# A hybrid decoder block on one core: gate rows ahead of the rotary angles, four banks for the spread maxima, the attention mask after the memory heads

## The edit

- DVE computes the gate rows first. The rotary angles (`angles`) come in head 0 after the convolution and the masked maximum `nmd`; their sines on ACT come at the end of head 0, and the sign turn and the first step of the mask (`turn_signs`) follow head 0 on DVE.
- The gate columns (`ceT`) are copied between the second and the third of head 0's four convolution tiles, not after the fourth.
- The four spread matmuls write banks 2, 3, 6 and 7 and wait for no copy; before they shared banks 6 and 7.
- POOL builds the mask after the splits of all four memory heads, not after those of the first. The positions, angles and the mask's integer table move into the mask's memory.

```diff
@@ memory
+    rcos_at = masks.at
+    turned = Region(nc, keep.at + RING, rcos_at)
+    post, ang, m4 = turned.tensor(...)
-    post, ang, m4 = start.tensor(...)
@@ POOL
             for j in range(N_MEM):
                 rest(j, j % 4)
-            pool.wait_ge(w_split, N_MEM)
+            with pool.Fori(1, H) as h:
+                for j in range(N_MEM):
+                    rest(N_MEM * h + j, j % 4)
+            pool.wait_ge(w_split, N_MEM * H)
+            pool.wait_ge(sines_done, 1)
+            pool.wait_ge(m4_ready, 1)
             own.step(g.memset(amask[:, :, 0:T + P], 0.0))
...
-            pool.wait_ge(m4_ready, 1)
             table("amask", g.affine_select(out=m2, ...))
-            with pool.Fori(1, H) as h:
-                for j in range(N_MEM):
-                    rest(N_MEM * h + j, j % 4)
@@ TensorE, mem_gates
                 for h in range(H):
-                    if h >= 2:
-                        pe.wait_ge(nmb_ready, h - 1)
-                    mm(ps[:, 6 + h % 2, :], head_sel[:, h, :], gat[0:H, 1, :], start=True, stop=True).then_inc(nmb_mm, 1)
+                    mm(ps[:, (2, 3, 6, 7)[h], :], head_sel[:, h, :], gat[0:H, 1, :], start=True, stop=True).then_inc(nmb_mm, 1)
@@ ACT, ahead of the gates' Exp and Ln
-            sc.wait_ge(angle_ready, 2)
-            a(rcos[:], ang[:, 1, :], ACT.Sin).then_inc(sines_ready, 1)
-            a(rsin[:], ang[:, 2, :], ACT.Sin).then_inc(sines_ready, 1)
@@ ACT, mem_head
                 if first:
                     sc.wait_ge(gate_cols, 1)
                     a(expE[:], ceT[:, :, 32:32 + H], ACT.Exp).then_inc(gate_cols, 1)
-                    sc.wait_ge(sines_done, 1)
                     for n in range(H):
                         sc.wait_ge(nmb_mm, n + 1)
-                        nc.scalar.copy(nmb[:, n, :], ps[:, 6 + n % 2, :]).then_inc(nmb_ready, 1)
+                        nc.scalar.copy(nmb[:, n, :], ps[:, (2, 3, 6, 7)[n], :]).then_inc(nmb_ready, 1)
...
                 following(1)
+                if first:
+                    sc.wait_ge(angle_ready, 2)
+                    a(rcos[:], ang[:, 1, :], ACT.Sin).then_inc(sines_ready, 1)
+                    a(rsin[:], ang[:, 2, :], ACT.Sin).then_inc(sines_ready, 1)
@@ DVE, ahead of the gate rows (17 operations on 32 x 512)
-            dve.wait_ge(pos_in, DMA)
-            own.step(ts(ang[:, 0, :], post[:], fcol[0:ROT, 0:1], None, ALU.mult))
-            for n, (shift, offset) in ...:
-                (8 operations)
@@ DVE, behind the gate rows
-            dve.wait_ge(sines_ready, 2)
-            ts(rsin[:], rsin[:], fcol[0:ROT, 1:2], None, ALU.mult).then_inc(sines_done, 1)
-            dve.wait_ge(m4_made, 1)
-            own.step(ts(m4[:], m4[:], 3, None, ALU.bitwise_and))
-            ts(amask[:, :, T + P:SC], m4[:].unsqueeze(1).to_broadcast([P, NT, P]), NEG, None, ALU.mult).then_inc(m4_ready, 1)
@@ DVE, mem_head
                 for j in range(4):
+                    if first and j == 2:
+                        dve.wait_ge(gate_T, 1)
+                        v.tensor_copy(ceT[:].rearrange("p i c -> p (i c)"), ps[:, 5, 0:NT * 64]).then_inc(gate_cols, 1)
                     dve.wait_ge(proj_out, N_MEM * h + j + 1)
...
                 if first:
-                    dve.wait_ge(gate_T, 1)
-                    v.tensor_copy(ceT[:].rearrange("p i c -> p (i c)"), ps[:, 5, 0:NT * 64]).then_inc(gate_cols, 1)
                     dve.wait_ge(gate_cols, 2)
                     dve.wait_ge(nmb_ready, H)
...
                 tt(nmd[:]..., nmb[:, bass.ds(h, 1), :]..., cmask[:]..., ALU.add).then_inc(cols_ready, 1)
+                if first:
+                    angles()
@@ DVE, behind head 0
             mem_head(0, first=True)
+            turn_signs()
```

More of the change, by code:

```diff
@@ L228, in hybrid_block @@
     amask = masks.tensor("amask", [P, NT, SC])
+    rcos_at = masks.at
     rcos = masks.tensor("rcos", [ROT, T])
     rsin = masks.tensor("rsin", [ROT, T])
+    turned = Region(nc, keep.at + RING, rcos_at)
+    post = turned.tensor("post", [ROT, T], I32)
+    ang = turned.tensor("ang", [ROT, 3, T])
+    m4 = turned.tensor("m4", [P, P], I32)
     start = Region(nc, pre.at, mixed.end)
@@ L234, in hybrid_block @@
     frow = start.tensor("frow", [1, 2, P])
-    post = start.tensor("post", [ROT, T], I32)
-    ang = start.tensor("ang", [ROT, 3, T])
-    m4 = start.tensor("m4", [P, P], I32)
     wifh = start.tensor("wifh", [P, KD, 64], F32R)
@@ L1315, in _, with angles, turn_signs @@
             TOP = 3.1415925
-            dve.wait_ge(pos_in, DMA)
-            own.step(ts(ang[:, 0, :], post[:], fcol[0:ROT, 0:1], None, ALU.mult))
[L1318 to L1328, removed]
+            def angles():
+                dve.wait_ge(pos_in, DMA)
+                own.step(ts(ang[:, 0, :], post[:], fcol[0:ROT, 0:1], None, ALU.mult))
+                turns = rcos
+                for n, (shift, offset) in enumerate(((0.25, float(np.pi) / 2), (0.0, 0.0))):
+                    a1 = ang[:, n + 1, :]
+                    own.step(ts(turns[:], ang[:, 0, :], 1.0 / TWO_PI, shift, ALU.mult, ALU.add))
+                    own.step(ts(turns[:], turns[:], MAGIC, None, ALU.add))
+                    own.step(ts(turns[:], turns[:], MAGIC, None, ALU.subtract))
+                    own.step(stt(a1, turns[:], -C1, ang[:, 0, :], ALU.mult, ALU.add))
+                    own.step(stt(a1, turns[:], -C2, a1, ALU.mult, ALU.add))
+                    own.step(stt(a1, turns[:], -C3, a1, ALU.mult, ALU.add))
+                    own.step(ts(a1, a1, offset, TOP, ALU.add, ALU.min))
+                    ts(a1, a1, -TOP, None, ALU.max).then_inc(angle_ready, 1)
+            def turn_signs():
+                dve.wait_ge(sines_ready, 2)
+                ts(rsin[:], rsin[:], fcol[0:ROT, 1:2], None, ALU.mult).then_inc(sines_done, 1)
+                dve.wait_ge(m4_made, 1)
+                own.step(ts(m4[:], m4[:], 3, None, ALU.bitwise_and))
+                ts(amask[:, :, T + P:SC], m4[:].unsqueeze(1).to_broadcast([P, NT, P]), NEG, None, ALU.mult).then_inc(m4_ready, 1)
             R = slice(0, H)
@@ L1411, in mem_head @@
                         ALU.mult, ALU.mult).then_inc(mem_ready, 1)
-            own.begin(0, 36)
+            own.begin(0, 52)
             mem_head(0, first=True)
+            turn_signs()
             own.end(1)
```

## What the kernel has to compute

```python
xn   = rms_norm(h, g_mix)
proj = xn @ w_in                       # 3 x 1536 attention, 4 x 1024 mLSTM, 2 x 4 gates, 2 x 1024 branch gates
q, k = silu(causal_conv(mq | mk))      # 4 taps, per channel
i, f = mi + b_i, log_sigmoid(mf + b_f)
# per head: A[t, s] = (q_t . k_s / 16) * exp(b_t - b_s + i_s - m_t), s <= t, b = cumsum(f)
# m_t = the running maximum; h~ = (A @ v) / max(|rowsum A|, exp(-m_t)), layer norm, * sigmoid(mo)
# attention: 3 groups of 4 heads, the first 32 of 128 dims turned by cos/sin(position * freq), masked
h    = h + (sigmoid(ga) * (A @ w_A) + sigmoid(gm) * (M @ w_M)) @ w_o
out  = rms_norm(h + moe(rms_norm(h)))  # top 4 of 32 experts
```

## Baseline

| | |
|---|---|
| time, median of 3 | 2150.99 us (2149.54 to 2151.02) |
| span of the profiled execution | 2148.6 us |
| TensorE matmul busy | 2034.6 us (95%) |
| VectorE (DVE) busy | 1177.3 us (55%) |
| ScalarE (ACT) busy | 893.5 us (42%) |
| GpSimd (POOL) busy | 385.0 us (18%) |
| TensorE's share of the chain that ended last | 89% |

### Its profile

How to read it: one execution, slowest core, us unless ns; L and a number is a source line. 1 busy time by engine, 2 the same in 40 slices (tenths; PEclk the granted TensorE clock), 3 DMA queues, 4 the chain that set the end, 5 groups by cost and what they waited for, 6 DMA issues and landing times.

```text
span 2148.6 us, 24227 instructions
## 1 busy us (share of the span) xinstructions
PE 2034.6 (95%) x8333; PEld 1465.1 (68%) x8333; DVE 1177.3 (55%) x1233; ACT 893.5 (42%) x890; POOL 385.0 (18%) x385
## 2 busy tenths in 40 slices
PE   7799999999999959999999999999999999999991
PEld 5587787888788547667667667667667667667660
DVE  7255556454301247656656656646646646646634
ACT  5343422333422125545445445445445445445421
POOL 4333354333244011010010010010010010010000
PEclk9899999999999968999999999999999999999996
DMA  5122232222432526898889888888899889888845
GB/s 149 49 79 79 69 81 69 70 75 76 134 98 67 228 104 255 317 323 333 323 324 333 326 321 334 325 320 334 323 318 337 323 318 335 324 316 333 324 148 209
DMA packets 189158, 494.33 MB, mean 230 GB/s; under 512 B 16920, under 2 KB 115296, under 8 KB 155744
## 3 DMA queue, kind: packets, MB, share of 16 engines
q1 hardware_dynamic: 179072, 474.89, 62.7%
q0 software_dynamic: 9360, 16.80, 2.1%
q10 hardware_dynamic: 688, 2.13, 0.2%
HBM read 490.10 MB, written 20.97 MB: 238 GB/s over the span
## 4 chain that ended last, share of the span: by engine, by line
PE 89%; DVE 5%; issue 2%; ACT 1%; DMA 1%; POOL 0%; DVEq 0%; POOLq 0%; ACTq 0%; SPq 0%
PE ps L951 20%; PE ps L938 11%; PE ps L935 11%; PE ps L936 11%; PE ps L678 8%; PE ps L680 8%; PE ps L679 8%; PE ps L858 3%; PE ps L929 1%; PE ps L960 1%; DVE gt L1635 1%; PE ps L810 1%; PE ps L922 1%; PE ps L725 1%; PE ps L736 1%
## 5 line engine op out<-in xcount | busy, mean ns | idle before, releaser
L1629 DVE TENSOR_TENSOR gul<-guw,guh 128x2048 fp32r<-128x2048 f32 x256 | 583.4, 2290 | 418.0 <-ACT guh L1209 418.0
L1209 ACT CAST guh<-guw 128x2048 fp32r<-128x2048 f32 x256 | 488.6, 1910 | 243.4 <-PE ps L938 243.4
L951 PE MATMUL ps<-dnw,actT 128*128 128x512 f32 x1024 | 444.7, 592 | 0.0
L935 PE MATMUL ps<-guh,xTh 128*128 128x512 f32 x1024 | 410.3, 401 | 0.0
L936 PE MATMUL ps<-gul,xTh 128*128 128x512 f32 x1024 | 403.4, 394 | 0.0
L951 PEld LDWEIGHTS ps<-dnw,actT 128*128 128x128 f32 x1024 | 194.6, 190 | 234.2 <-issue 229.6
L532 POOL TENSOR_TENSOR split<-wraw,split 128x1024 fp32r<-128x1024 f32 (+1 forms) x100 | 242.0, 2426 | 416.5 <-ACT split L1014 415.9
L938 PE MATMUL ps<-guh,xTl 128*128 128x512 f32 x1024 | 279.2, 394 | 0.0
L678 PE MATMUL ps<-xh,split 128*128 128x512 f32 x672 | 269.6, 401 | 0.6 <-DVE attT L1459 0.6
L680 PE MATMUL ps<-xh,split 128*128 128x512 f32 x672 | 264.9, 394 | 0.0
L679 PE MATMUL ps<-xl,split 128*128 128x512 f32 x672 | 264.8, 394 | 0.0
(11 more groups left out here) (281 smaller groups left out, 1844.3 us busy)
## 6 DMA issues: line engine op xcount, KB each, us to landing
guw<-in_w_gate_up SPq DMA_DIRECT2D x256, 1024.0 KB, 6.7
dnw<-in_w_down SPq DMA_DIRECT2D x128, 1024.0 KB, 4.9
wraw<-in_w_in SPq DMA_DIRECT2D x84, 512.0 KB, 3.8
guw<-y_rows SPq DMA_DIRECT2D x4, 2048.0 KB, 15.7
hres<-in_x SPq DMA_DIRECT2D x8, 512.0 KB, 6.1
wraw<-in_w_mlstm_out SPq DMA_DIRECT2D x8, 512.0 KB, 3.7
wmix<-in_w_mix_out SPq DMA_DIRECT2D x8, 512.0 KB, 6.8
wraw<-in_w_attn_out SPq DMA_DIRECT2D x8, 256.0 KB, 2.8
```

What stands on the lines that cost most here:

```text
L935: mm(ps[:, GUB + n, :], xTh[:, k, :], guh[k % 4][:, cols], start=False, stop=False)
L951: last = mm(ps[:, DNB + n, :], actT[:, k, :], dnw[:, k, n * BANK:(n + 1) * BANK], start=False, stop=(k == KD - 1))
L1209: nc.scalar.copy(guh[k % 4][:], guw[:, k, :]).then_inc(gu_rounded, 1)
L1629: tt(gul[:, k, :], guw[:, k, :], guh[k % 4][:], ALU.subtract).then_inc(gu_split, 1)
```

## Timing with the edit

The edit saved 0.77% of the run time.

The changed kernel takes 2133.53 us (median of 4, 2131.42 to 2136.30) against 2150.81 us (median of 4) in the same runs: ratio 0.9923, 95% interval 0.9909 to 0.9937, 17.3 us less. Timed once more, in a later set, it takes 2134.49 us (median of 5) against 2150.18 us, ratio 0.993 (0.9916 to 0.9943), 15.7 us less. The profiled execution of the changed kernel has a span of 2134.5 us against 2148.6 us, 14.1 us less, and is the slowest of its four. Both intervals lie clear of 1: the kernel is faster by 0.6% to 0.9%.

What follows compares the result with a forecast made beforehand. TensorE was taken to bound the kernel, with back-to-back projection matmuls around one hole. 14.0 us for the hole and 2.3 for the clock make 16.3: 2150.99 - 16.3 + 0.3 = 2135.0 us, range 2132.0 to 2140.0.

Steps and rivals of the forecast that it cites:

- The hole: TensorE's wait among head 0's spread matmuls: with four banks tile 4 starts near 55.5 us instead of 69.56, 14.0 us less.
- The clock: Tile 4's first 12 matmuls: without idle time they run at 2.4 GHz, not 1.2 GHz, 2.3 us less.
- the way to a slower kernel: Four-row spreads drop the clock anyway, slow through tiles 4 to 8: 22.8 us more, 2157.8 us; chance of slower 0.02.
- What was moved: Angles (9 to 13 us of DVE), sines, sign turn and POOL's 7.5 us mask should stay hidden; 0.3 us allowed.
- the 3 us that were allowed: Head 1's convolution on DVE: sines and sign turn delay it by about 3 us.
- the 0.3 us added for it: Allowance on the total for the delay of head 1's convolution and for the moved mask on POOL.
- the loop of waits: Head 0's spreads: TensorE waits 12.30 us for ACT's bank copy, ACT for gate columns, DVE copies them after its convolution.

## Afterwards

### Why the prediction was right

**The main cause.** The time fell because TensorE no longer stands 12.30 us among the spread matmuls of head 0. It stood there for ACT to copy the first spread bank, and ACT stood for gate columns that DVE copied behind its convolution. With four banks alone put into the kernel before, it takes 2134.58 us against 2150.44, 15.9 us less; the whole change measures 17.3 and 15.7 us in two sets, and the intervals of all three overlap.

**The hole, predicted 14.0 us.** The step "tile 4 starts two pairs of 1.98 us behind the start of the spreads instead of 18.0 us" was right in mechanism. From the start of the spreads to tile 4 the profiled run needs 5.21 us and a second trace 3.63, against 17.99 before: 12.8 and 14.4 us.

**The clock, predicted 2.3 us.** This is the mis-sized term. The prediction put the lower clock down to the hole and let it vanish with it. The changed kernel has no idle time there and falls to 1.2 GHz all the same: 2 us into the block of spreads in the profiled run, and 0.3 us behind the block in a second trace. Tile 4 still has about 8 slow matmuls instead of 12, and from its start to the end of head 0 (the first `memT`) it takes 46.50 and 46.42 us against 47.11 before: 0.6 and 0.7 us came of the 2.3. In the profiled run most of the spreads were slow too (5.28 us where two pairs make 3.96), which is in the 12.8 us of the hole. In the kernel before, too, the clock fell at 54.0 us (granted clock 1.00 from 53 to 54 us, 0.50 from 54 to 55), less than half a microsecond after the first pair of spreads had ended at 53.55: the hole had hardly begun.

The same term was named as the way to a slower kernel, with the spreads as the cause. That cause was right, and its length, 3.4 to 6.8 us in two traces, far from the five tiles it would have needed. With one spread after every second chunk of tile 4 the clock stayed at 2.4 GHz in both of two traces, and with the block unbroken it fell in all of three; so the block is shown as the cause, by five traces. What it is in the block was not tested: the spreads differ from their neighbours both in their 4 partitions and in being plain float32. A block of plain float32 matmuls with 128 partitions (head 0's `qkf`, 3.17 us, with 0.9 us of transposes ahead) kept 2.4 GHz in both traces of the changed kernel, which speaks for the 4 partitions without settling it.

**The sum.** From the gate transposes to the first `memT` the kernel before takes 65.49 us, the profiled run of the change 52.10 and a second trace 50.43: 13.4 and 15.1 us less, of the 16.3 that the terms add up to. The medians moved by 17.3 and 15.7 us. That they meet the forecast 16.0 (16.3 less 0.3) so closely is in part luck. Outside this path eight traces of this kernel and its variants differ by up to 1.6 us in when the transposes start and by up to 2.2 us in what lies behind the first `memT`, and the runs of the changed kernel spread over 4.9 us in the first set. What the medians moved beyond the path, 0.6 to 3.9 us, was not traced to a cause.

**What was moved stayed hidden.** The angles take 59.94 to 71.3 us on DVE and leave it 14.58 us of idle time. The mask on POOL lies at 234.9 to 242.8 us (7.9 us, told as 7.5); the first attention split follows directly and ends at 245.3 us, 5.0 us before TensorE starts on it, where the prediction said over 10. TensorE waits for neither: its waits up to 330 us are 1.8 us for `hh`, the heads' outputs, as before, and 0.3 us for `vh`, also as before. POOL in the changed kernel:

```profile
234.89 2.24 POOL L545 MEMSET amask<- 128x2560 f32 x1
...
242.17 0.63 POOL L553 TENSOR_SCALAR_AFFINE_SELECT amask<-amask 128x512 f32<-128x512 f32 x1
242.89 4.74 POOL L534 TENSOR_TENSOR split<-wraw,split 128x1024 fp32r<-128x1024 f32 x2
```

The sines cost ACT two table loads behind head 0:

```profile
103.64 1.28 ACT L1127 ACT_TABLE_LOAD   x1
104.94 0.63 ACT L1127 ACTIVATE rcos<-ang 32x512 f32<-32x512 f32 x1
105.48 0.61 ACT L1128 ACTIVATE rsin<-ang 32x512 f32<-32x512 f32 x1
108.51 1.28 ACT L1083 ACT_TABLE_LOAD   x1 [2.42 <-PE ps L683]
109.81 0.59 ACT L1083 COPY raw<-ps 128x512 f32<-128x512 f32 x1
```

The second one holds the copy of head 1's third tile 1.3 us, and the load of the same line comes once more at 163.99 us, in head 2, where the kernel before has none. The sign turn starts head 1's convolution at 107.76 us, where the shift alone would have put it at 120.12 - 13.70 = 106.42: 1.3 us, not the 3 us that were allowed. None of this reached TensorE, so the 0.3 us added for it were not needed. The Trainium skill, "ScalarE: Activation LUTs", section "What ACT_TABLE_LOAD costs", gives 1283 ns for the load and 1380 ns for a drain, 2.66 us for every switch. The trace agrees on the load (1.28 us) and not on the drain: the load starts at the end of the operation ahead of it (103.63 us), and the first Sin starts 1.30 us after the load's start.

**What the parts are worth.** The prediction told the loop of waits as one thing. It can be cut in two places. Four banks alone do all that can be measured: 2134.58 us, and the whole change 2133.53 and 2134.49. The reordering adds 0.5 us between the gate transposes and the first `memT` (50.96 us with the banks alone, 50.43 in the change's second trace), of which 0.25 us is a wait ahead of tile 6, and nothing that the medians show. The reordering alone brings about three quarters: with the spreads sharing two banks again TensorE waits 1.32 us and the kernel takes 2138.34 us, 12.1 us less than before. With gate rows first alone, the columns again behind the whole convolution, the hole is still 6.46 us and the time 2143.55 us, 6.9 us less. The early copy of the columns was not put into the kernel before by itself, and the angles and the mask were not moved one at a time.

### What to carry to other kernels

Follow a wait through every engine before reordering any of them: here three engines' order made the loop, and two more PSUM banks, idle at the time, cut it where TensorE waited. Gains of cuts in one loop don't add up (12.1 us and 15.9 us alone, 15.7 to 17.3 together), so try the smallest alone. A term for the clock should not rest on idle time alone: look at what TensorE does just before it falls.

### What the runs showed of the hardware

- Without any idle time on TensorE the granted clock fell to 1.2 GHz within, or under 1 us behind, a block of about 4 us of float32 matmuls with 4 partitions (three of three traces with the block unbroken: for 6.8 us in the profiled change, 3.4 us in its second trace, 3.4 us with the banks alone), and did not fall where the same matmuls lay 1.6 us apart among full ones (two of two). The length differs between runs of one kernel, and with it the path through head 0, by 1.7 us. The Trainium skill, "TensorE: Matmul & The Clock Gate", part 1, section "What's actually happening", says that the same kernel measures different numbers of slow matmuls from run to run; the two traces of the change, with 6.8 and 3.4 us at 1.2 GHz, agree.
- DVE work stretches while POOL splits weights. The subtraction between the two scans of the gate rows takes 2.71 us in the kernel before, where a split runs (40.39 to 43.06 us), and 0.68 us in the changed kernel, where POOL is idle. Before:

```profile
40.89 2.71 DVE L1342 TENSOR_TENSOR ce<-gat 4x512 f32<-4x512 f32 x1
```

  The changed kernel, where the split comes 0.4 us ahead of the second scan:

```profile
34.55 1.21 DVE L1350 TENSOR_TENSOR_SCAN gat<-ones_row,gat 4x512 f32<-4x512 f32 x1
35.80 0.68 DVE L1352 TENSOR_TENSOR ce<-gat 4x512 f32<-4x512 f32 x1
36.51 3.32 DVE L1353 TENSOR_TENSOR_SCAN gat<-ones_row,ce 4x512 f32<-4x512 f32 x1
```

```profile
36.11 2.64 POOL L534 TENSOR_TENSOR split<-wraw,split 128x1024 fp32r<-128x1024 f32 x1 [10.91 <-ACT split L1015]
```

  The second scan takes 3.32 us and ends 1.1 us behind POOL's split (36.11 to 38.75); the first, of the same shape and with POOL idle, takes 1.21. The second scan was in no trace seen without a split beside it, so its own price is taken from the first. The Trainium skill, "SBUF — State Buffer", section "SBUF: two separate sides", tells of a port pair that is locked for a whole instruction, by a POOL operation or by a DVE operation with two SBUF inputs, whichever starts first, the other being held meanwhile; the trace agrees, with 2.0 us added to the 0.68 us subtraction and 2.1 us to the 1.21 us scan.
